# Moving the first block's transposes ahead of the modulation matmuls, and the last block's gMLP output matmuls ahead of its LayerNorm

### Which function is being tuned?

```python
c_act = silu(c)
shift, scale, gate = split(c_act @ w_ada + b_ada, 3)
h = rms_norm(x, norm_g) * (1 + scale) + shift
a, a_glu, a_gate, u, v, b_gate = split(h @ w_in)        # 1024 columns each
# group A: conv module
a = depthwise_conv31(a * sigmoid(a_glu)) + conv_b
y_a = silu(layer_norm(a, conv_ln_g, conv_ln_b)) * silu(a_gate)
# group B: gMLP, chunks of 128 positions, 8 heads
v = einsum("hpq,bnqhd->bnphd", w_s, layer_norm(v, ...)) + b_s
y_b = u * v * silu(b_gate)
x = x + gate * (concat(y_a, y_b) @ w_out)
out = rms_norm(x, final_g)
```

### Which lines change?

For block 0, the transposes are put into the program ahead of the modulation matmuls, into PSUM banks 4 to 7 (the modulation sums use 0 to 3), and the evictions stay behind the extraction of shift and scale. For the last block, the eight `ub` matmuls of each of the 4 x 2 output accumulations are put ahead of the LayerNorm, each accumulation in a bank of its own (all eight banks); after the LayerNorm the eight `convb` matmuls of each accumulation complete it. The other blocks keep the order `convb`, then `ub`.

```diff
-        def stage_XT(i):
+        def stage_XT(i, pb=None, part="both"):
             nb4 = max(1, KD // 2)
-            pb = ps_alloc.get(4 if nb4 > 2 else nb4)
-            for q in range(NT):
+            if pb is None:
+                pb = ps_alloc.get(4 if nb4 > 2 else nb4)
+            for q in (range(NT) if part in ("both", "T") else []):
...
-            for j in range(KD):
+            for j in (range(KD) if part in ("both", "E") else []):
...
+        def out_mm(q, n, pbn, js, first, last):
+            for j in js:
+                src = convb if j < KC else ub
+                jj = j % KC
+                key = ("convb", jj) if j < KC else ("ub", jj)
+                S_.op("pe", lambda e, src=src, jj=jj, j=j: e.matmul(
+                    bank(pbn, OW), lhsT=src[:, jj, q * 128:(q + 1) * 128],
+                    rhs=wout[:, j, n * OW:(n + 1) * OW],
+                    start=(first and j == js[0]), stop=(last and j == js[-1])),
+                    reads=[key, ("wout", j)], writes=[("ps", pbn)])
+
+        def stage_out_yb_first(i):
+            assert NT * NO <= 8
+            for q in range(NT):
+                for n in range(NO):
+                    out_mm(q, n, q * NO + n, list(range(KC, 2 * KC)), True, False)
+
+        def stage_out(i, yb_done=False):
             for q in range(NT):
...
-                pb = ps_alloc.get(NO)
+                pb = q * NO if yb_done else ps_alloc.get(NO)
                 for n in range(NO):
...
+                    if yb_done:
+                        out_mm(q, n, pb + n, list(range(KC)), False, True)
+                    else:
+                        out_mm(q, n, pb + n, list(range(2 * KC)), True, True)
...
         stage_Xpre(0)
+        stage_XT(0, pb=4, part="T")
         prologue_part1()
         prologue_extract()
-        stage_XT(0)
+        stage_XT(0, pb=4, part="E")
...
         stage_out_pre(NB - 1)
+        stage_out_yb_first(NB - 1)
         stage_lnapply_gate(NB - 1, None)
-        stage_out(NB - 1)
+        stage_out(NB - 1, yb_done=True)
```

More of the change, by code:

```diff
@@ L848, in stage_out_pre @@
                 dma1("sp", ("ld_xres", q), xres[:, q, :], x_ap[t0:t0 + 128, :], writes=[("xres", q)])
-        def stage_out(i):
+        def out_mm(q, n, pbn, js, first, last):
[14 more added lines that the diff above has]
+        def stage_out(i, yb_done=False):
             for q in range(NT):
```

### Where does the old version spend its time?

One profiled execution on the slowest core, in us unless ns is written; L12 is line 12 of the kernel. 1 busy time (PEld: TensorE's weight loads), 2 busy tenths in 40 slices (PEclk: granted clock), 3 DMA queues, 4 the chain that ended last, 5 costly groups with the idle time before them and its releaser, 6 DMA issues.

```text
span 1506.8 us, 25557 instructions; the slowest of 8 cores (1478.5 to 1506.8 us)
## 1 busy us (share of the span) xinstructions
PE 1267.4 (84%) x9200; PEld 638.5 (42%) x9200; DVE 702.1 (47%) x1182; ACT 583.5 (39%) x948; POOL 104.5 (7%) x183
## 2 busy tenths in 40 slices
PE   2763765598999899988999899989998999899947
PEld 1321322254445544453445444544454445534613
DVE  2211024445545464456445645554554644464662
ACT  1001120056424652375226632563246523651551
POOL 1211020000100001000100010001000000001001
PEclk9886787899999999999999999999999999999968
DMA  6695959741234232342235124413341324133001
GB/s 214 129 189 145 237 99 230 264 170 57 99 121 145 114 112 97 114 183 77 91 140 197 57 98 154 169 57 112 142 163 61 126 99 169 57 112 138 4 1 56
DMA packets 54655, 188.40 MB, mean 125 GB/s; under 512 B 4610, under 2 KB 25090, under 8 KB 41219
## 3 DMA queue, kind: packets, MB, share of 16 engines
q1 hardware_dynamic: 28804, 157.41, 29.7%
q0 software_dynamic: 25728, 29.36, 9.8%
HBM read 169.98 MB, written 29.36 MB: 132 GB/s over the span
## 4 chain that ended last, share of the span: by engine, by line
PE 65%; DMA 11%; DVE 9%; ACT 8%; issue 4%; POOL 1%; SPq 0%; DVEq 0%; ACTq 0%; POOLq 0%
PE ps L545 26%; PE ps L860 15%; PE ps L664 7%; PE ps L786 7%; DMA sb_wst<-w_in 5%; DMA sb_xres<-w_out 3%; PE ps L726 2%; ACT sb_convsq L754 2%; PE ps L345 2%; DMA sb_xt<-x 2%; ACT sb_convb L750 2%; DVE sb_Lw L695 2%; DVE sb_var_sb L815 2%; DVE sb_ntmp L599 1%; DVE sb_convb L612 1%
## 5 line engine op out<-in xcount | busy, mean ns | idle before, releaser
L545 PE MATMUL ps<-sb_hT,sb_wst 128*128 128x512 bf16 x2560 | 605.3, 393 | 74.0 <-DMA sb_wst<-w_in 54.5
L545 PEld LDWEIGHTS ps<-sb_hT,sb_wst 128*128 128x128 bf16 x2560 | 252.1, 101 | 388.1 <-issue 130.5
L786 PE MATMUL ps<-sb_Rsb,sb_Lw 128*128 128x128 bf16 x2304 | 158.0, 220 | 33.3 <-DVE sb_Lw L695 27.4
L695 DVE TENSOR_TENSOR sb_Lw<-sb_maskP,sb_W3b 128x1152 bf16<-128x1152 bf16 x256 | 177.4, 752 | 15.0 <-PE ps L786 14.9
L786 PEld LDWEIGHTS ps<-sb_Rsb,sb_Lw 128*128 128x128 bf16 x2304 | 133.1, 97 | 63.2 <-issue 53.0
L860 PE MATMUL ps<-sb_wout,sb_convb 128*128 128x512 bf16 x512 | 124.4, 384 | 19.3 <-DVE sb_convb L612 19.3
L569 DVE SCALAR_TENSOR_TENSOR sb_G<-sb_th,ps 128x512 bf16<-128x512 bf16 x64 | 44.0, 688 | 181.5 <-PE ps L786 102.5
L649 ACT ACTIVATE sb_sgb<-ps 128x512 bf16<-128x512 f32 x64 | 38.2, 597 | 224.1 <-PE ps L825 194.7
L860 PE MATMUL ps<-sb_wout,sb_ub 128*128 128x512 bf16 x512 | 122.7, 383 | 0.0
L664 PE MATMUL ps<-sb_wst,sb_hT 128*128 128x512 bf16 x512 | 112.5, 379 | 11.9 <-ACT sb_sga L632 11.8
L869 ACT ACTIVATE sb_junk<-sb_xres 128x1024 bf16<-128x1024 f32 x32 | 33.8, 1057 | 173.7 <-DVE sb_xres L865 173.7
(11 more groups left out here) (90 smaller groups left out, 1060.8 us busy)
## 6 DMA issues: line engine op xcount, KB each, us to landing
sb_wst<-wbf_scratch SPq DMA_DIRECT2D x84, 1024.0 KB, 5.9
sb_xt<-x SPq DMA_DIRECT2D x32, 512.0 KB, 5.6
sb_xres<-x SPq DMA_DIRECT2D x32, 512.0 KB, 7.8
out<-sb_xres POOLq DMA_DIRECT2D x32, 512.0 KB, 3.0
wbf_scratch<-sb_wst SPq DMA_DIRECT2D x12, 1024.0 KB, 8.7
sb_wst<-w_in POOLq DMA_DIRECT2D x32, 256.0 KB, 13.3
sb_xres<-w_out SPq DMA_DIRECT2D x16, 512.0 KB, 9.4
sb_wst<-w_in POOLq DMA_DIRECT2D x8, 512.0 KB, 18.5
```

Of the source, the lines that this page charges most:

```text
L545: S_.op("pe", lambda e, j=j, slot=slot, cc=cc, b=b, hb=hb: e.matmul(bank(b, TB), lhsT=wst[:, slot, j, cc * 128:(cc + 1) * 128], rhs=hT[:, ...
L695: S_.op("dve", lambda e, c=c, g=g, slot=slot: e.tensor_tensor(out=Lw[:, slot, :, :, :], in0=maskP[:], in1=W3b[:, c, g, :].rearrange("p (j ...
L786: S_.op("pe", lambda e, g=g, jj=jj, b=b, rs=rs, sl_=sl_: e.matmul(ps[:, b, g * 128:(g + 1) * 128], lhsT=Lw[:, sl_, jj, :, :].rearrange("p ...
```

### How fast was the old version?

| what | value |
|---|---|
| time, median of 2 runs | 1507.07 us (1505.34 to 1508.8) |
| time of the profiled execution | 1508.39 us |
| its span (slowest core; all cores) | 1506.8 us (1478.5 to 1506.8) |
| TensorE busy, whole span | 1267.4 us (84%) |
| TensorE busy, 60 to 80 us / 80 to 100 us | 7.12 / 15.98 us |
| TensorE busy, 1440 to 1450 / 1450 to 1460 / 1460 to 1470 us | 1.93 / 1.50 / 4.84 us |
| granted TensorE clock in those three stretches | 0.61 / 0.50 / 0.50 |
| granted clock, 1470 to 1480 / 1480 to 1490 us | 0.86 / 1.00 |
| VectorE busy, 1450 to 1460 / 1460 to 1470 us | 8.59 / 6.47 us |

### What was expected?

The end was taken as bound by VectorE's in-order tile finish: 1470.5 + 4.53 + 3 x 5.25 = 1490.8 instead of 1501.1 us, transposes nothing, so 10 us off: 1497 us, 8 times in 10 within 1491 to 1502.

### Faster or slower?

About level: a run takes 0.46% less time than it did.

Against the kernel before, the changed kernel took 0.9954 of the time (95% interval 0.9936 to 0.9971): 6.9 us of 1504.73, between 4.4 and 9.6. A second comparison, on other runs, gave 0.9932 (0.9911 to 0.9953), or 10.2 us. The medians of the first were 1504.73 us before (31 runs) and 1499.03 us after (32 runs).

What follows compares the result with a forecast made beforehand.

Steps and rivals of the forecast that it cites:

- The transposes are worth nothing.: Program start: the moved transposes fit into the gap before the modulation matmuls, off the path to the first weight load; counted nothing.
- The gMLP matmuls fit into the idle stretch.: Last block: 64 gMLP matmuls take 15.2 us in TensorE's idle time from near 1444.4, ending near 1461; some 57 remain.
- The 15 us are not all gained, because VectorE will set the end.: Program end: saving 15 us needs TensorE to set the end; VectorE's in-order finish takes about 5.25 us a tile, TensorE 3.8.
- The first tile: Last block's first row tile: last matmul near 1470.5 us, eight at the low clock taking 3.62, then a 4.53 us finish.
- 10 us off.: Whole program: the last scaling ends at 1490.8 us instead of 1501.1, so 10 us less.
- The 1497 us: Whole program: the predicted time with the change, after 10 us off.
- a disturbed weight stream in the first block: First block: the 21.47 us load and two like it, each a fifth longer, cost 13 us against 10 gained: 1510 us.

### Why was the prediction right?

The main cause, outright: 64 of the last 121 matmuls were moved into time in which TensorE stood idle, and this shortened the program by 9.1 us, from 62.89 to 53.75 us between the read of the last block's mean sum and the end (medians of the eight cores, which are up to 0.9 us apart before and 0.4 after). With these matmuls moved alone the mean span over the cores fell by 9.1 us, with a standard error of 1.4; with the transposes moved alone, by 0.1, with 0.9.

- **"The transposes are worth nothing."** Right. The last eight ran at 25.77 to 26.78 us, and TensorE still stood idle for 1.54 us before the modulation matmuls. Their old time became idle time: the wait for the first weights grew from 10.45 to 16.68 us, and the first projection matmul started at 78.67 instead of 78.54 us. The loads themselves are issued by GpSimd from 62.7 us on in both kernels, when the modulation matmuls have ended. One detail was misread: the prediction had the first projection matmul wait until 89.6 us. The load that lands there releases the second group of 32; the first starts at 78.5. The conclusion does not hang on this.
- **"The gMLP matmuls fit into the idle stretch."** Right: 64 took 15.64 us from 1442.79 on, against 15.2 and "a few more while the clock is low", before the LayerNorm had delivered its last chunk at 1466.4. The low clock came twice. TensorE had run single matmuls with gaps of 0.76 to 0.87 us between them before 1442.8, and the granted clock was 0.50, that is 1.2 GHz, from 1444 to 1446 us; in the unbroken stream of matmuls it was 1.00, 2.4 GHz, from 1450 to 1460. When single matmuls waited for the LayerNorm, it fell again, to a mean of 0.66 from 1460 to 1470 and 0.50 at the end of that stretch. The Trainium skill says in "TensorE: Matmul & The Clock Gate", Part 1, that half clock is the idle state and that activity releases it. These stretches agree.
- **"The 15 us are not all gained, because VectorE will set the end."** Right, and the step that made the sum come out. Each row tile ends with two additions, a wait for ScalarE's square (1.40 us), a wait for the root on GpSimd (0.83) and the scaling, and VectorE does the next tile's additions only after that: 5.06 us a tile, where 5.25 were forecast and TensorE needed only about 3.5 (sixteen matmuls of 0.216 at full clock). TensorE was done at 1480.7 us, the last scaling at 1490.0. An experiment shows that it is the order of VectorE's list: with the additions put ahead of the previous tile's scaling, the same instructions took 3.10 to 3.80 us between scalings, and the end came 3.3 us earlier. With only half of the matmuls moved, 6.5 of the 9.1 us were gained, and TensorE still set the end; the second half was worth only 2.7, since VectorE took over. The Trainium skill has VectorE's queue as strictly first in, first out ("PSUM — Partial Sum Buffer", "Engine vs sequencer instructions"). The additions of the last three tiles agree: they followed the scaling without idle time, though their matmuls were done.
- **The first tile** was the term that was mis-sized, by about 1.2 us: its last matmul was forecast 2.7 us after the last LayerNorm chunk reached TensorE, and VectorE's second addition began at 1470.52, 4.0 us after it (1466.51), since the granted clock was 0.50 until about 1470. The three quicker tiles (5.06 instead of 5.25) took back 0.6 of that and the first tile's finish 0.2. From the last chunk to the last scaling's end it was 33.3 us before, 23.0 by the forecast and 23.5 measured (core 3 before, core 0 after).
- **"10 us off."** The first comparison showed 6.9 us (4.4 to 9.6), the second 10.2 (7.1 to 13.4 from its interval), the trace 9.1; the forecast of 10 lies just outside the first interval, and 9.1 inside both. The 1497 us were counted from 1507.07, the median of two executions, where 31 gave 1504.73. That it lies so near the measured 1499.03 is in part luck, since the same gain counted from 1504.73 gives 1494.7. The time is that of the slowest of eight cores, and in the two traces most of the difference between cores arises in the first block, at whose end they were up to 29 us apart before and 27 after. This scatter is larger than the gain; the mean over the cores, 10.3 us lower with a standard error of 1.05 when the whole change was timed again, is the better measure.

The way it could have ended slower, a disturbed weight stream in the first block, did not occur: the first block's mean sum was read between 335 and 364 us in both kernels, and with the transposes moved alone the mean span did not rise.

### What carries over to other kernels?

When work is moved off an engine's last stretch, sum what is left on every engine behind it: here 64 matmuls of about 0.24 us left TensorE's tail, about 15 us, and 9.1 us were gained, because the in-order finish on VectorE, hidden until then, set the end. In a drain, put an engine's instructions that are ready (the next tile's additions) ahead of the one that waits for two other engines; that was worth another 3.3 us here. A prologue step is worth moving only if the chain of waits runs through it. Here what followed waited for a load that was issued at the same time as before, and the time saved turned into idle time.

### What did the runs show that was not expected?

The moved matmuls kept the clock up where they ran (1.00 from 1450 to 1460 us, 0.50 there before), but it did not last through the trickle: 0.66 from 1460 to 1470, and the 25 matmuls after it took 7.30 us, 0.29 each. At full clock eight take 1.73 us, 0.216 each.

When the clock came back differed from core to core by more than a microsecond, and this shows in the end of the program only where TensorE sets it: with half of the matmuls moved the cores took 55.6 to 56.6 us from the mean sum to the end, with the additions put first 49.7 to 50.7, and with the whole change, where VectorE sets the end, 53.5 to 53.9, although TensorE was done between 14.2 and 15.1 us after the last LayerNorm chunk.

A store issued by GpSimd occupied it for 0.57 us, and once the additions were put first and the tiles came closer together, the root of the last tile had to wait for it.
